# Seven block products instead of eight in three gate chunks of the third branch

### What is the reference?

```python
D_MODEL, SEQ, DEC_SEQ, DEPTH, BRANCH_W = 1024, 512, 32, 2, 512
...
def trunk_layer(x, ...):
    a_in, a_gate, u, v, q, k, vv, g = jnp.split(x @ w_in, IN_SPLITS, axis=-1)
    ...
    y_a = jax.nn.silu(layer_norm(causal_dwconv(conv_ext, conv_w, conv_b), conv_ln_g, conv_ln_b))
    ...
    gates = jax.nn.sigmoid(g.reshape(bsz, t_len, N_BRANCH, D_MODEL) + b_gate)
    merged = (gates[:, :, 0] * (y_a @ w_branch[0])
              + gates[:, :, 1] * (y_b @ w_branch[1])
              + gates[:, :, 2] * (y_c @ w_branch[2]))
    x = layer_norm(DN_ALPHA * x + merged @ w_out, ln1_g, ln1_b)
    ...
```

### Which lines change?

In the pairs 1, 2 and 3 of the third branch the gate chunk's product (256 output rows, 1024 features, 544 tokens) is cut into 2 x 2 x 2 blocks and made of seven block products of 12 matmuls. These need four sums of token blocks (`gate_turned`, once per layer), four sums of weight blocks per chunk, their high and low parts, three snapshots of the running bank per chunk by ScalarE and three additions on VectorE before the sigmoids. The products are interleaved with the units of the branch chunk. Pair 0 stays as it was on TensorE. The low parts of `ya` are made in four instructions of two tiles and no longer in eight of one. The diff also has new buffers and semaphores, moves the `sqc` buffers, and makes the load of the last output chunk wait for the fifth product of pair 3; that is left out here.

```diff
                                        acc_free[b], c.up(acc_free[b]))
                         if after:
                             after(b)
-                        if n == 2 and b == 2:
-                            hi()
...
+                def gate_first_blocks(i):
+                    if i < 4:
+                        s = SLOT[gate_chunk(l, i)]
+                        assert turn[0] == gate_chunk(l, i)
+                        turn[0] += 1
+                        act.wait_ge(raw_full[s], c.take(raw_full[s], 16))
+                        act.wait_ge(gs_made, 4 * gquad(l, i) + 2)
+                        A(wh[s][:, 0:CHUNK // 2], raw[s][:, 0:CHUNK // 2], ACT.Copy).then_inc(hi_full[s], c.up(hi_full[s]))
+
+                def gate_second_blocks(i):
+                    if i < 4:
+                        s = SLOT[gate_chunk(l, i)]
+                        A(wh[s][:, CHUNK // 2:], raw[s][:, CHUNK // 2:], ACT.Copy).then_inc(gback_hi, 1)
+
+                def gate_two_sums(i):
+                    if i < 4:
+                        act.wait_ge(gs_made, 4 * gquad(l, i) + 3)
+                        A(gshi[:, :, :], gsraw[:, :, :], ACT.Copy).then_inc(gs_hi, 1)
+
+                def gate_last_sum(i):
+                    if i < 4:
+                        act.wait_ge(gs_made, 4 * gquad(l, i) + 4)
+                        A(gshi4[:, :], gsraw4[:, :], ACT.Copy).then_inc(gs_hi, 1)
+
+                def gate_turned_hi(j):
+                    act.wait_ge(gt_made, 4 * (l + 1))
+                    if j != T4N:
+                        act.wait_ge(ya_full, 2 * CT * (l + 1))
+                    A(gth[j][:, :, :], gtraw[j][:, :, :], ACT.Copy).then_inc(gt_hi, 1)
+
+                def make_ready(b):
+                    if b == 1:
+                        gate_turned_hi(T2)
+                        gate_first_blocks(1)
+                        gate_turned_hi(T3)
+                    if b == 2:
+                        gate_two_sums(1)
+                        gate_second_blocks(1)
+                    if b == 3:
+                        gate_turned_hi(T1)
+                        gate_last_sum(1)
+
+                def gate_snapshot(name, i, product):
+                    act.wait_ge(gprod_full, 7 * gquad(l, i) + product)
+                    A(snap[0][name][:, :], GA[:, 0:HALF], ACT.Copy).then_inc(gsnapped, 1)
+
+                def gate_sigmoid(i, b, added=None):
+                    if added is None:
+                        act.wait_ge(gprod_full, 7 * gquad(l, i) + 6)
+                        act.wait_ge(m_sum, c.seen(m_sum))
+                    else:
+                        act.wait_ge(gcombined, 3 * gquad(l, i) + added)
+                    A(tmp[:, b, :], GA[:, 0:HALF] if added is None else tmp[:, b, :], ACT.Sigmoid,
+                      bias=col(par, PAR["b_gate"] + 8 * BRANCHES[2] + 2 * i + b % 2)).then_inc(gate_made, 1)
+
+                def block_gates(i):
+                    gate_snapshot("m1", i, 1)
+                    hi()
+                    gate_snapshot("u1", i, 3)
+                    gate_sigmoid(i, 0, 1)
+                    gate_snapshot("u3", i, 5)
+                    gate_sigmoid(i, 3, 2)
+                    if i == 3:
+                        hi()
+                    gate_first_blocks(i + 1)
+                    gate_two_sums(i + 1)
+                    gate_sigmoid(i, 2)
+                    gate_last_sum(i + 1)
+                    gate_second_blocks(i + 1)
+                    gate_sigmoid(i, 1, 3)
...
-                            gates(i, n, mixed_hi if (n, i) == (0, 3) else squares if (n, i) == (1, 2) else None)
+                            gates(i, n, mixed_hi if (n, i) == (0, 3) else squares if (n, i) == (1, 2)
+                                  else make_ready if n == 2 else None,
+                                  first=(lambda: gate_turned_hi(T4N)) if n == 2 else None)
...
-            def conv_lo(h):
-                for t in range(CT):
-                    dve.wait_ge(ln_hi, c.take(ln_hi))
+            def conv_low(h):
+                for t in [slice(2 * j, 2 * j + 2) for j in range(2)]:
+                    dve.wait_ge(ln_hi, c.take(ln_hi, 2))
                     v.tensor_tensor(ya[1][:, t, dcol(h)], acc[:, t, dcol(h)], ya[0][:, t, dcol(h)].bitcast(F32),
-                                    ALU.subtract).then_inc(ya_full, c.up(ya_full))
+                                    ALU.subtract).then_inc(ya_full, c.up(ya_full, 2))
...
+                def gate_turned():
+                    dve.wait_ge(glu_stored, 16 * 2 * CT * (l + 1))
+                    dve.wait_ge(ln_var, 2 * (l + 1))
+                    x_at = [[xT[:, 4 * k_:4 * k_ + 4, dcol(h)] for h in range(2)] for k_ in range(2)]
+                    for n, (j, a, b) in enumerate(((T1, x_at[0][1], x_at[0][0]), (T3, x_at[1][1], x_at[0][1]),
+                                                   (T2, x_at[1][1], gtraw[T1][:, :, :]),
+                                                   (T4N, x_at[1][0], gtraw[T2][:, :, :]))):
+                        if n > 1:
+                            dve.wait_ge(gt_made, 4 * l + (1 if n == 2 else 3))
+                        v.tensor_tensor(gtraw[j][:, :, :], a, b, ALU.subtract).then_inc(gt_made, 1)
+
+                def gate_turned_lo(j):
+                    dve.wait_ge(gt_hi, 4 * l + G_ORDER[j])
+                    v.tensor_tensor(gtl[j][:, :, :], gtraw[j][:, :, :], gth[j][:, :, :].bitcast(F32),
+                                    ALU.subtract).then_inc(gt_ready, 1)
...
+                def gate_three_sums(i):
+                    if i < 4:
+                        a11, a12, a21, a22 = gate_blocks(i)
+                        j, q = gate_chunk(l, i), gquad(l, i)
+                        dve.wait_ge(raw_full[SLOT[j]], 16 * (SLOT[:j + 1].count(SLOT[j]) - (1 if SLOT[j] < 2 else 0)))
+                        if i > 1:
+                            dve.wait_ge(gprod_full, 7 * (q - 1) + 5)
+                        v.tensor_tensor(gate_sum(0), a21, a22, ALU.add).then_inc(gs_made, 1)
+                        dve.wait_ge(gs_made, 4 * q + 1)
+                        v.tensor_tensor(a21, a11, a21, ALU.subtract).then_inc(gs_made, 1)
+                        v.tensor_tensor(gate_sum(1), gate_sum(0), a11, ALU.subtract).then_inc(gs_made, 1)
+
+                def gate_fourth_sum(i):
+                    if i < 4:
+                        a11, a12, a21, a22 = gate_blocks(i)
+                        q = gquad(l, i)
+                        dve.wait_ge(gs_made, 4 * q + 3)
+                        if i > 1:
+                            dve.wait_ge(gprod_full, 7 * (q - 1) + 6)
+                        v.tensor_tensor(gate_sum(2), a12, gate_sum(1), ALU.subtract).then_inc(gs_made, 1)
+
+                def gate_first_low(i):
+                    if i < 4:
+                        s, n = SLOT[turn[0]], CHUNK // 2
+                        assert turn[0] == gate_chunk(l, i)
+                        turn[0] += 1
+                        dve.wait_ge(hi_full[s], c.take(hi_full[s]))
+                        dve.wait_ge(gs_made, 4 * gquad(l, i) + 3)
+                        v.tensor_tensor(wl[s][:, 0:n], raw[s][:, 0:n], wh[s][:, 0:n].bitcast(F32), ALU.subtract).then_inc(
+                            lo_full[s], c.up(lo_full[s]))
+
+                def gate_back_low(i):
+                    if i < 4:
+                        s, n = SLOT[gate_chunk(l, i)], CHUNK // 2
+                        dve.wait_ge(gs_made, 4 * gquad(l, i) + 4)
+                        dve.wait_ge(gback_hi, gquad(l, i) + 1)
+                        v.tensor_tensor(wl[s][:, n:], raw[s][:, n:], wh[s][:, n:].bitcast(F32), ALU.subtract).then_inc(
+                            lo_full[s], c.up(lo_full[s]))
+
+                def gate_two_lows(i):
+                    if i < 4:
+                        dve.wait_ge(gs_hi, 2 * gquad(l, i) + 1)
+                        dve.wait_ge(gs_made, 4 * gquad(l, i) + 4)
+                        v.tensor_tensor(gslo[:, :, :], gsraw[:, :, :], gshi[:, :, :].bitcast(F32), ALU.subtract).then_inc(
+                            gs_ready, 1)
+
+                def gate_last_low(i):
+                    if i < 4:
+                        dve.wait_ge(gs_hi, 2 * gquad(l, i) + 2)
+                        v.tensor_tensor(gslo4[:, :], gsraw4[:, :], gshi4[:, :].bitcast(F32), ALU.subtract).then_inc(
+                            gs_ready, 1)
+
+                def gate_add(i, b, bank, name, product, snapshot):
+                    dve.wait_ge(gprod_full, 7 * gquad(l, i) + product)
+                    dve.wait_ge(gsnapped, 3 * gquad(l, i) + snapshot)
+                    dve.wait_ge(m_sum, c.seen(m_sum) if b != 1 else c.seen(m_sum, 1))
+                    v.tensor_tensor(tmp[:, b, :], bank[:, 0:HALF], snap[0][name][:, :], ALU.add).then_inc(gcombined, 1)
...
+                def block_products(i):
+                    def one(b):
+                        t, cols = 2 * i + b % 2, (b // 2 * HALF, (b // 2 + 1) * HALF)
```

(169 more changed lines are left out.)

### What does the profiler show before the change?

One profiled execution on the slowest core, in us unless ns is written; L12 is line 12 of the kernel. 1 busy time (PEld: TensorE's weight loads), 2 busy tenths in 40 slices (PEclk: granted clock), 3 DMA queues, 4 the chain that ended last, 5 costly groups with the idle time before them and its releaser, 6 DMA issues.

```text
span 1739.6 us, 32719 instructions
## 1 busy us (share of the span) xinstructions
PE 1725.9 (99%) x13778; PEld 1692.2 (97%) x13778; DVE 1365.6 (78%) x1967; ACT 856.9 (49%) x1402; POOL 101.6 (6%) x159
## 2 busy tenths in 40 slices
PE   9999999999999999999999999999999999999997
PEld 9998899999999999999999989999999999999997
DVE  5698778664799999877667887777558999998675
ACT  4246532263366665645442565333535656656443
POOL 0025100000010000000000350000001000000000
PEclk9999999999999999999999999999999999999999
DMA  5432122222213222355524221223232222223554
GB/s 177 150 124 74 38 86 87 73 86 97 78 69 122 98 98 99 109 182 177 170 96 156 94 74 61 75 85 95 76 98 97 74 98 98 97 99 133 177 168 132
DMA packets 36514, 186.00 MB, mean 107 GB/s; under 512 B 7376, under 2 KB 11728, under 8 KB 18192
## 3 DMA queue, kind: packets, MB, share of 16 engines
q1 hardware_dynamic: 34672, 176.28, 30.2%
q10 hardware_dynamic: 1696, 7.64, 1.2%
HBM read 176.75 MB, written 7.15 MB: 106 GB/s over the span
## 4 chain that ended last, share of the span: by engine, by line
PE 93%; DVE 5%; DMA 1%; issue 1%; ACT 1%; ACTq 0%; DVEq 0%
PE acc L2086 22%; PE acc L2092 22%; PE acc L2091 22%; PE score L2086 5%; PE score L2092 5%; PE score L2091 5%; PE small L2091 1%; PE small L2092 1%; PE small L2086 1%; PE score L2173 1%; PE turned L2091 1%; PE turned L2092 1%; PE turned L2086 1%; PE small L2224 1%; PE turned L2204 1%; DVE acc L1421 1%
## 5 line engine op out<-in xcount | busy, mean ns | idle before, releaser
L2086 PE MATMUL acc<-xh,wh 128*128 128x272 f32 x1880 | 550.7, 293 | 1.3 <-DVE xl L1157 1.1
L2092 PE MATMUL acc<-xh,wl 128*128 128x272 f32 x1880 | 541.9, 288 | 0.0
L2091 PE MATMUL acc<-xl,wh 128*128 128x272 f32 x1880 | 540.9, 288 | 0.0
L2086 PEld LDWEIGHTS acc<-xh,wh 128*128 128x128 f32 x1880 | 354.0, 188 | 9.0 <-issue 5.0
L1203 DVE TENSOR_TENSOR wl<-raw,wh 128x2048 fp32r<-128x2048 f32 (+2 forms) x116 | 231.5, 1995 | 163.1 <-ACT wh L592 162.3
L2091 PEld LDWEIGHTS acc<-xl,wh 128*128 128x128 f32 x1880 | 354.1, 188 | 0.0
L2092 PEld LDWEIGHTS acc<-xh,wl 128*128 128x128 f32 x1880 | 353.2, 188 | 0.0
L592 ACT ACTIVATE wh<-raw 128x2048 fp32r<-128x2048 f32 (+2 forms) x136 | 232.8, 1712 | 159.9 <-DMA raw<-wdn 112.8
L2086 PE MATMUL acc<-fhh,wh 128*128 128x272 f32 x704 | 203.1, 288 | 0.3 <-DVE wl L1203 0.2
L2091 PE MATMUL acc<-fll,wh 128*128 128x272 f32 x704 | 202.5, 288 | 0.0
L2092 PE MATMUL acc<-fhh,wl 128*128 128x272 f32 x704 | 202.3, 287 | 0.0
(11 more groups left out here) (351 smaller groups left out, 3959.1 us busy)
## 6 DMA issues: line engine op xcount, KB each, us to landing
raw<-win SPq DMA_DIRECT2D x50, 1024.0 KB, 5.0
raw<-wup SPq DMA_DIRECT2D x44, 1024.0 KB, 5.0
raw<-wdn SPq DMA_DIRECT2D x32, 1024.0 KB, 4.9
raw<-wbr SPq DMA_DIRECT2D x24, 512.0 KB, 3.6
raw<-wdn SPq DMA_DIRECT2D x16, 768.0 KB, 4.2
raw<-wout SPq DMA_DIRECT2D x8, 1024.0 KB, 5.1
v_out<-vfm ACTq DMA_DIRECT2D x2, 1088.0 KB, 9.3
k_out<-k ACTq DMA_DIRECT2D x2, 1088.0 KB, 5.0
```

What stands on the lines that cost most here:

```text
L2086: first = mm(out, a, xs[0], start=start, stop=False, skip_group_check=onto)
L2091: mm(out, a, xs[1], start=False, stop=False, skip_group_check=onto)
L2092: return mm(out, b, xs[0], start=False, stop=stop, skip_group_check=onto)
```

### How long did it take before?

| what | value |
|---|---|
| median of 3 runs | 1741.15 us |
| profiled execution, its own time | 1741.31 us |
| its span | 1739.6 us |
| PE busy | 1725.9 us (99%), 13778 matmuls |
| DVE (VectorE) busy | 1365.6 us (78%) |
| ACT (ScalarE) busy | 856.9 us (49%) |
| chain that ended last | PE 93%, DVE 5% |
| 370 to 390 us: PE, DVE, ACT busy | 20.00, 12.92, 15.19 us |
| 390 to 408 us: PE, DVE, ACT busy | 18.00, 8.44, 6.43 us |
| granted TensorE clock | 0.998 of full speed |

### What happened to the run time?

Change in run time: +0.52%.

The changed kernel takes 1750.09 us (median of 6 runs, 1749.46 to 1751.95) against 1741.15 us before; the ratio is 1.0052, 95% interval 1.0042 to 1.0063. The forecast was slower, 1745.3 us, with 1741 to 1750 us as its range: the direction is right, the size is half of what came.

The account below looks back on a forecast made before the run. The prediction took TensorE to bound the kernel: 9.0 us saved against 13.3 us of new waiting (6.7 per layer) made it 4.3 us slower, 1745.3 us, range 1741 to 1750; chances 0.08 faster, 0.34 the same, 0.58 slower.

Parts of the forecast that it names:

- the waiting itself: Third branch, both layers: TensorE waits 6.7 us per layer, 5.9 in pair 1 and 0.8 in pairs 2 and 3.
- some 20 us of sums and splits: VectorE, from 373.8 us: preparation of 21.5 us, about 20 with overlap, so pair 0's products start near 394 us.
- The saving: Gate chunk, pairs 1 to 3: six block products of twelve matmuls fall away, three per layer, 9.0 us.
- 4.3 us slower: Whole kernel: 13.3 us of TensorE waiting in both layers against 9.0 us saved.
- the forecast chain from the fifth product to the next snapshot: Pairs 2 and 3: about 12.4 us through VectorE's work against 12.0 us of TensorE's, 0.4 us of waiting each.
- VectorE's 512-column instructions: VectorE's preparation ahead of pair 0's products: five instructions at an estimated 0.7 us each, from the 544 row.
- The forecast's last additions: Whole kernel: 5.9 + 0.8 = 6.7 us of waiting per layer, 13.3 in both, against 9.0 saved, giving 1745.3 us.
- wait for the snapshot in pair 1: Third block product of pair 1: TensorE waits 5.6 us per layer for ScalarE's first snapshot, ending at 399.4 us.
- rest of pair 1: First two block products of pair 1: 0.3 us per layer waiting for the low half of the weights.
- pairs 2 and 3: Third branch: TensorE waits 0.4 us in each of these pairs, 0.8 us per layer.

### Why the prediction had the right side and half of the size

**The main cause of the measured 8.9 us is one late start per layer.** TensorE waits 5.0 us in each of the two layers for a snapshot that ScalarE takes of the running bank, and runs at half its clock for some 20 matmuls behind each wait: 10.0 + 4.3 us against the 9.0 us that 72 matmuls fewer save. The prediction had the waiting itself by following the order of the programs: the third block product of pair 1 waits for ScalarE's first snapshot, which stands behind four copies of pair 0, which wait for VectorE, which has some 20 us of sums and splits to do first. It put the snapshot's end at 399.4 us; it came at 399.2, and TensorE waited 5.0 us in each layer, where 5.6 had been forecast. With 1.8 us of VectorE's work moved behind pair 0's products that wait was 3.2 us and the kernel took 1746.6 us. With block products in pairs 2 and 3 alone, which gives the preparation a whole pair more, TensorE had no wait in the pairs and the kernel took 1738.0 us, 3.3 us under the kernel before on the same chip.

**The saving was sized right.** 72 matmuls at 0.1256 us are 9.0 us, and TensorE ran 72 fewer. By the Trainium skill ("TensorE: Matmul & The Clock Gate", section "Back-to-back issue gap") the gap of an isolated matmul is N / 2.4 + 2.5 ns, for 272 columns an estimate of 116 ns. The trace has 126 ns at the full clock, in a stream of weight load and matmul, for which the same section of the Trainium skill says that both set the spacing; the trace's number decides.

**The step that failed: the forecast of "4.3 us slower" counted the wait only at its own length.** It priced the waiting as idle time, 13.3 us in both layers, and all work behind it at 0.1256 us a matmul; a cost that the wait leaves behind stood at nothing. In fact the granted clock fell from 1.00 to 0.50 while TensorE waited, and 21 matmuls behind the first wait and 19 behind the second took 4.3 us more than at the full pace, nearly the whole difference between the forecast and the measured 8.9 us. That the wait alone does it is shown by the kernel before with a bare 4.9 us wait per layer and no block products: it took 1755.9 us, 14.6 more, of which 9.8 are the waits and 4.6 the slow matmuls behind them. The profile of before could not show this in the stage, as its clock is 1.00 all through and TensorE has no wait there. The Trainium skill states the rule ("TensorE: Matmul & The Clock Gate", section "HAM oscillation — how this bites in real kernels"): a wait for data can throttle the engine, and the work behind it then starts cold. The trace agrees, with 0.50 behind the 5.0 us wait. The cold gap of N / 1.2 that the same page of the Trainium skill gives (section "Back-to-back issue gap"), for 272 columns an estimate of 0.227 us, is what the trace has.

**Smaller terms, and some luck.** The wait for the snapshot came out 1.2 us under the forecast in both layers together. In pairs 2 and 3 the forecast chain from the fifth product to the next snapshot was 12.4 us and a wait of 0.4 us in each; in pair 2 of the first layer it took 12.2 us, and a pair is 0.3 us over its matmuls' time. A term was missing: in pair 3, VectorE takes the first output chunk's low part ahead of pair 3's products and stands idle for 2.4 us until ScalarE has its high part. So pair 3's last copies come later, and with them the second output chunk's weights: TensorE waits 0.5 us for them in each layer, and the second chunk ends 0.8 us later than it would. This reading is from the traces; no run tried it alone. These misses cancel almost to nothing, which is luck. VectorE's 512-column instructions, an estimate of 0.7 us in the forecast, took 0.68 to 0.69; by the Trainium skill ("VectorE: DVE Perf Modes", section "The TRN2 errata — SBUF-src ops pay a fixed extra latency per instruction") a float32 tensor_tensor addition is (N + 151) / 0.96 ns, 0.691 us, and the trace agrees. The forecast's last additions are off by 0.1 to 0.2 us: 6.7 us doubled is 13.4 and not 13.3, and the sum then gives 1745.5 us and not 1745.3.

**The sum.**

| term, both layers | forecast | measured |
|---|---|---|
| 72 matmuls fewer | -9.0 | -9.0 |
| wait for the snapshot in pair 1 | +11.2 | +10.0 |
| rest of pair 1 (pause before the second product and the like) | +0.6 | +0.8 |
| half clock behind the wait | 0 | +4.3 |
| pairs 2 and 3 | +1.6 | +1.2 |
| output projection's second chunk | 0 | +1.6 |
| sum | +4.4 (+4.3 in the text) | +8.9 of 8.9 |

The measured terms are read from the timelines of both layers of one execution, and the 8.9 us is a difference of medians, so that they agree to 0.1 us is in part chance: before the third branch and behind the output projection the two profiled executions differ by up to 0.5 us, and the executions of one kernel by about 2 us (1741.0 to 1742.7 us before).

**The range** ended at 1750.0 us, 0.1 us short: it allowed for waits of another length, and for no cost that a wait leaves behind.

### What carries over to other kernels?

Before you move work off a saturated TensorE onto another engine, write down that engine's serial program for the first use, not its average load: in the third branch of the first layer VectorE was busy for 36.5 of 72.3 us before the change, and after it was 5 us late at the first use. Price a forecast wait of some 5 us with about 20 matmuls behind it at half the clock, 2.2 us here, and check first whether the saving can start one step later: two thirds of the block products without the wait (1738.0 us) beat all of them with it (1750.1 us). And where an engine works in program order, look for what stands ahead of a small instruction that releases TensorE: here four copies ahead of a 0.4 us snapshot.

### What did the runs show of the hardware?

- In a wait of 5.0 us the granted clock fell to 0.50 while TensorE stood idle, and it came back only after 20 matmuls in the first layer and 18 in the second. Around waits of 2.7 and 3.2 us it fell in the first layer of the profiled executions and not in the second: behind the 3.2 us there are 12 slow matmuls in the first layer (1.4 us more than at full pace) and none in the second. With this wait the ten executions lie between 1742.5 and 1748.5 us, a spread of 6 us where the kernel before and the changed one have 2.5 to 2.9 us.
- The first matmul behind such a wait shows 0.6 us and those of the half clock 0.43 us, where 0.29 is the rule: the column of durations gives the clock away without the clock's own view.
- A wait costs a little more than its row says. TensorE starts a matmul every 0.126 us, but the last one before a wait is shown with 0.29 us, and the wait is counted from its end: from start to start, the 5.02 us wait of the first layer cost 5.17 us.
